# Task sequences of three engines written out as text, and row scaling of the second norm moved to ScalarE for three tiles

## What was changed

`filler()`, `plan()` and the table of durations `took()` are gone. In their place stand three strings with the sequences of TensorE, ScalarE and VectorE, and one with the banks; `orders()` reads them into the same `ORDER`, `BANK` and `FREE`. A letter takes the next task of its stream (within one stream the sequence is fixed), a number repeats the letter before it, and on TensorE `-` holds back the second half of a group of matmuls until `.`, so that other tasks stand between the halves. The strings were found by local search. The row scaling NN of the second norm is done by ScalarE for the tiles 1 to 3 and stays on VectorE for tile 0; the transposing DMAs of those tiles wait for ScalarE accordingly. The loads and stores and the sequence of them are those of before.

```diff
@@ -128,6 +128,7 @@
 
 ON_ACT = ()
 F1A = (0, 1, 2, 3, 4, 5, 6, 7)
+NN_ACT = (1, 2, 3)
 
 
 def eng(x):
@@ -141,6 +142,8 @@
         return "A" if x[1] or "NS" in ON_ACT else "D"
     if k == "F1":
         return "A" if x[1] < 4 and x[2] in F1A else "D"
+    if k == "NN":
+        return "A" if x[1] in NN_ACT else "D"
     return "A" if k in ON_ACT else "D"
 
 
@@ -151,114 +154,6 @@
 
 def group(task):
     return task[:-1] if task[0] in HALVES else task
-
-
-def filler():
...
-def plan():
...
-ORDER, BANK, FREE = plan()
...
+PE_ORDER = (
+    "AT6AT2q4Aq2Aqr2BrBrBrBrBrQBVB2VbV-b.baV-a.bCTaT3bTaT2bTaQbaVbaBcbaQYbd-a.bBaVbC-a.bQ-ab.ScBabaYQ-b.aVbaYbBdabaQbSYaBVQ-ab.C-b.acBbaQ-b.daBbC-a.bQSabBa"
+    "c-b.aAbC-a.bdaT2bYT2aT2bT2SaQ-b.aAbBV-a.baQ-b.aYbcbaVBabdabQaSCBbabcV-ab.aQ-b.ad-b.abYVBabQabCacSbaBQ-ba.d-b.BabC-a.bQYSaBbAcabQ-ab.dBaT2bSTaTbAT2aTbT"
+    "CabQabVabBQc-a.bBaV-b.daYbAaQ-b.abSVabVBabQ-a.bCabAabBcabQ-ab.dBbaCbaQaSYbBC-a.bcabQ-a.bdaBbc-a.bQSababBCadbabCac-ba.bAabcbSaCadbaSc-b.Yad-b.abCSabd-a"
+    ".bcaObaObd-a.bSaObO2abOabO2aObYOabO2aObOaObSOababAN2aN2bN3abNF2-ab.F-a.bFabFabF2-ba.YaFbaGbGbG-a.bGbGabGbG2abFbF2abF2-b.FbaF2baGbG-b.GabGabGabG-ab.Gba"
+    "GbF-ab.F-b.FbaFbFabF2-b.aF-b.bYGbaG2-ba.baGabGbaGbG-ab.GbaF-b.F-b.FbaFbFabFbFabFb2YG2aGaGb2Gb2O2GOGOGO7YO36FOF10GFG2FGFGF2G3F3G5F2GF7GFG5F3GFG3F2G4FGF"
+    "GF3GF3GF2GF2GFG2FGFGF2GFGF2G2F6G5FGF2G2F4G3F2G6F5G2F2G4F2GFG5F2G2FGF3GF3GFG6FGF3G2FGFG10"
+)
+ACT_ORDER = (
+    "X3RXRT6Q2BQEBQEBQEQBEBEBQ2EBEBEuRluRlrurlulrulrulrurlQurlBuErlQurluBrElurlulruQlrBurluErlQurluBlrEurlQurBlERrulQulrBurlEuQRlruBrulElQrurlBurluErlulrul"
+    "rurluQlrulrBEurlulurlQruBlruElrQurlBuEruRl2rurlurluQrluBlruElruQrlulrBurElRQulruBrEluQlBruElrulrQuBlrEurlurlulrulQruZrBluErQlurBlEulrulrulrQulrulruBrE"
+    "lulruQlrulrBulErQulBruElurlQruBlruElrulruQlrBuElrulruQlrBuErlulrulrZurlulrulurlrurlulrulrulrulrulrurlulrurlulrulrulruMlruZlrulrulruMlurNlrNuN2rul2FruF"
+    "lruFlruFlruF2lruFrlFru2lu2rlu2rluruFulF2rulFuF2urlF2urulurul3ruru2rlurluruFulF2urluF2rulFurFuFul2rulurlurlururluruluruFulF2urluF2urluFruF2ul2r2KZK4Mn2"
+    "MKnMn2K2Mn3N4FK2F2NMF3NFN2F2nKFKMn3FN2F2NF3NF80"
+)
+DVE_ORDER = (
+    "x3AxAT2A2t4B4XBXBVBX2Bx2VvVx2vVCT4vT4vyVv3sDcBvc2vYEyvsVCvBvSDcyXvsYvBVcYv2cEyBsSYvXv2VXxBvCXDc2v2BcExvxCvxSBv2yDscAc2vBvCET2vYT5SvTvXAv2VyvsBX2YDcv2X"
+    "Vc2vEBvSCv2Dc2Vyscv2BvEYvVxBvCv2SDc2vxBcyEvxvsCBYvSvDBcxvcAcvET2SvT2BvAT4Cv3VvBDcvyscVcvYEvAvBSVv2Vv2BCAv2DvcBvc2EyvCsBvSYv2DCcfvc2vBEvBDvWSWcvW2vcCBv"
+    "cvWEvyvDcsCWcvScADvWCEWcvSvcYcDEv2ScCcvcEvDc2vOvcOvESOyvOsKO2vOvOKO2vYOvO2KvO2vOSKn4vAvN3vNv5ysYv3G2pGzvGpGzv2pG2vzvpGzv2pzv2pvzGvGv2GvGvyGpvzGvpGzv2p"
+    "zv2pzv2sGpvzvpzGv2YG2v2Gv2GvypzGvGpzv2pzGv2spzv2pv2zpzG2v4YGOyOGOGOG2O2GOsO6YO28N4OFOF3O2FOFON4F2OG3NFGN2GF5NF3G5F2GFG2F4GFG3F2GFG2FGFGFGF2G4FG2F5G2F3"
+    "GF2G2F3GFG3FGF2G2FGFGFG2FGFG3F5GF2GFG5F2G2F5G3FGFGFG2FGF4G2F2G4F2G2F2GF3G2F2GFGFGFGFG3FG2FG10"
+)
+BANKS = (
+    "012345670561234705455561526317657657657657656576767657575767675656567676565667676576576576576565676776575757565656767675756767665757575756756756567676"
+    "675656567677655675757756567575675766576576576576576576576575675675675676567567567567567567567657657657657657676767657675675675756756750162375401623754"
+    "016237540162375401623754016237540162375401641623750416237546027135460271354602713546027135460271354602713546027135460271354602713546027135460271315341"
+    "6531302746513046502741365027413506247135062471350624713506247135062471350624713506"
+)
+
+
+def stream(text):
+    out, n = [], 0
+    for ch in text + " ":
+        if ch.isdigit():
+            n = 10 * n + int(ch)
+            continue
+        out += out[-1:] * (n - 1)
+        n = 0
+        out.append(ch)
+    return out[:-1]
...
+def task_streams():
+
+    late = lambda t: [(t, h * 4 + m) for m in range(4) for h in range(2)]
+    projections = [(t, it) for t in range(1, 4) for t, it in late(t)]
+    first = [(0, m) for m in range(8)]
+    norms = [(t, kc) for t in range(4) for kc in range(8)]
+    blocks = [(t, b) for t in range(4) for b in range(4)]
+    pairs = [(t, p) for t in range(4) for p in range(2)]
+    values = [(0, 3 - b) for b in range(4)] + [(t, b) for t in range(1, 4) for b in range(4)]
+    steps = [(s, f) for s in range(16) for f in range(8)]
+    outs = [(s, tbi, fh) for s in range(16) for tbi in range(4) for fh in range(2)]
+    both = lambda kind, keys: [(kind,) + k + (h,) for k in keys for h in range(2)]
+    one = lambda kind, keys: [(kind,) + k for k in keys]
+    conv = lambda p: [(t, j, p) for t, j in blocks]
+    att = lambda kind, n: [(kind, m) for m in range(n)]
+    ada = [("A", ci) for ci in ADA_HEAD + ADA_MID]
+    paired = [n for n in range(NU) if UNITS[n][2] == 2]
+    pe = {"T": one("T", [k for k in norms if k[0] not in TURN1]), "A": ada, "q": [("Q", 0, m, 0) for m in range(7)], "r": [("Q", 0, m, 1) for m in range(7)],
+          "Q": both("Q", [(0, 7)] + projections), "B": one("QB", first + projections), "V": both("V", values), "C": both("C", conv(0)), "c": both("C", conv(1)), "d": both("C", conv(2)),
+          "S": one("SC", blocks), "Y": one("SA", blocks), "O": [("O", t, b, fh, p) for t, b in blocks for fh in range(2) for p in range(2)], "N": one("N", [k for k in norms if k[0] not in TURN2]),
+          "F": both("F1", steps), "G": both("F2", outs), "a": att("PA", NU), "b": att("PB", PB_END)}
+    act = {"X": one("X", [k for k in blocks if eng(("X",) + k) == "A"]), "R": one("XR", pairs), "T": [("T", 0, kc) for kc in (4, 5, 6, 7, 0, 1, 2, 3) if on_act(("T", 0, kc))], "Q": one("Q", first + projections),
+           "B": one("QB", first + projections), "E": one("QE", first + projections), "u": att("AU", NB), "l": att("AL", NU), "r": att("AR", NU), "Z": att("RS", 4),
+           "K": one("NS", [k for k in blocks if eng(("NS",) + k) == "A"]), "M": one("NR", pairs), "N": one("N", [k for k in norms if on_act(("N",) + k)]), "n": one("NN", [k for k in blocks if eng(("NN",) + k) == "A"]),
+           "F": one("F1", [k for k in steps if on_act(("F1",) + k) or eng(("F1",) + k) == "A"])}
+    dve = {"X": one("X", [k for k in blocks if eng(("X",) + k) == "D"]), "x": one("XN", blocks), "T": one("T", [k for k in norms if not on_act(("T",) + k) and k[0] not in TURN1]),
+           "t": one("TM", [k for k in norms if k[0] == 0 and k[1] > 3 or k[0] in TURN1]), "B": one("QB", first + projections), "V": one("V", values), "C": one("C", conv(0)), "D": one("C", conv(1)), "E": one("C", conv(2)),
+           "c": one("CT", [k + (n,) for k in blocks for n in range(3)]), "S": one("SC", blocks), "Y": one("SA", blocks), "A": ada, "f": [("AF",)], "W": att("W", 8),
+           "O": [("O", t, b, fh, p) for t, b in blocks for fh in range(2) for p in range(2)], "K": one("NS", [k for k in blocks if eng(("NS",) + k) == "D"]), "n": one("NN", [k for k in blocks if eng(("NN",) + k) == "D"]),
+           "N": one("N", [k for k in norms if not on_act(("N",) + k)]), "F": one("F1", [k for k in steps if eng(("F1",) + k) == "D"]), "G": one("F2", outs),
+           "v": att("VA", NB), "p": [("VX", n) for n in paired], "z": [("VZ", n) for n in paired], "y": att("VY", 16), "s": att("VS", 16)}
+    return {"P": pe, "A": act, "D": dve}
+
+
+def orders():
+
+    order = {}
+    for e, text in (("P", PE_ORDER), ("A", ACT_ORDER), ("D", DVE_ORDER)):
+        streams, order[e] = task_streams()[e], []
+        letters, half = stream(text), None
+        for n, ch in enumerate(letters):
+            if ch == "-":
                 continue
+            if ch == ".":
+                order[e].append(half)
+                continue
+            x = streams[ch].pop(0)
+            order[e].append(x)
+            if e == "P" and x[0] in HALVES and not apart(x):
+                half = streams[ch].pop(0)
+                if letters[n + 1:n + 2] != ["-"]:
+                    order[e].append(half)
+        assert not any(streams.values()), [(k, v[:3]) for k, v in streams.items() if v]
+    bank, free, user, banks = {}, {}, {}, iter(BANKS)
+    for x in order["P"]:
         if x == ("PB", 0):
             for b in range(5):
                 user[b] = ("ATT", b)
+        if x[0] in ("PA", "PB") or group(x) in bank:
+            continue
+        bank[group(x)] = b = int(next(banks))
+        free[group(x)] = user.get(b)
+        user[b] = group(x)
     return order, bank, free
 
 
+ORDER, BANK, FREE = orders()
 
 
 def count():
...
@@ -978,7 +547,10 @@
         for t in TURN2:
             sp.wait_ge(p_o, NB)
             for b in range(4):
-                sp.wait_ge(v_ev, VEV[("NN", t, b)])
+                if eng(("NN", t, b)) == "A":
+                    sp.wait_ge(a_ev, AEV[("NN", t, b)])
+                else:
+                    sp.wait_ge(v_ev, VEV[("NN", t, b)])
                 sp.dma_start(out=h2T[t][:, :, b * 128:(b + 1) * 128], in_=xn2[t][:, b, :], transpose=True).then_inc(ld_turn2[t][b], 16)
         for t in range(1, 4):
             for tbi in range(4):
@@ -1367,6 +939,15 @@
                 if t > 1:
```

(22 more changed lines are left out.)

393 lines of the change are left out of this document (removed).

## The computation

```python
h = modulate(rms_norm(x, norm1_g), shift1, scale1)        # shift, scale, gate: silu(c) @ w_ada + b_ada
b_gate, c_gate, u, q, k, v = jnp.split(h @ w_in, IN_SPLITS, axis=-1)
y_conv = b_gate * causal_depthwise_conv(c_gate * u, conv_w)       # 3 taps
q, k = rms_norm(q, q_norm_g), rms_norm(k, k_norm_g)               # by head
y_attn = stick_breaking_attention(q, k, v)
#   z = q k^T / 8;  log_rem = reverse cumulated sum of log(1 - sigmoid(z))
#   a = exp(log_sigmoid(z) + log_rem), strictly causal;  o = a v
mix = jnp.concatenate([rms_norm(y_conv, conv_out_g), rms_norm(y_attn, attn_out_g)], axis=-1)
x = x + gate1 * (mix @ w_out)
h2 = modulate(rms_norm(x, norm2_g), shift2, scale2)
x = x + gate2 * (jnp.square(jax.nn.relu(h2 @ w_ff1)) @ w_ff2)
```

## The kernel as it stood

| | |
|---|---|
| median of 3 runs | 982.16 us (979.63 to 982.75) |
| profiled execution, its time | 980.91 us |
| its span, slowest core (all cores) | 979.4 us (977.0 to 979.4) |
| TensorE matmul busy | 918.7 us, 94%, 4984 matmuls |
| VectorE busy | 683.3 us, 70% |
| ScalarE busy | 554.7 us, 57% |
| chain that ended last, TensorE's share | 83% |
| mean granted TensorE clock, by core | 0.987 to 0.995 |

### One profiled run, no edit

How to read it: one execution, slowest core, us unless ns; L and a number is a source line. 1 busy time by engine, 2 the same in 40 slices (tenths; PEclk the granted TensorE clock), 3 DMA queues, 4 the chain that set the end, 5 groups by cost and what they waited for, 6 DMA issues and landing times.

```text
span 979.4 us, 18356 instructions; the slowest of 8 cores (977.0 to 979.4 us)
## 1 busy us (share of the span) xinstructions
PE 918.7 (94%) x4984; PEld 400.6 (41%) x4984; DVE 683.3 (70%) x1017; ACT 554.7 (57%) x797; POOL 29.5 (3%) x56
## 2 busy tenths in 40 slices
PE   1489999999999999999999999989999999999998
PEld 1234444444444434333333334434444444444443
DVE  1158968777757898938798989976655566665557
ACT  4068889998898987996878872452121111111110
POOL 4000000000000000000000000000000000000000
PEclk9699999999999999999999999999999999999999
DMA  9998202200632176067756556259055052200013
GB/s 180 162 210 189 87 2 45 44 1 16 138 83 48 53 176 117 2 98 127 127 82 101 83 119 215 81 93 163 11 87 86 1 87 39 49 1 1 37 65 158
DMA packets 30238, 84.80 MB, mean 87 GB/s; under 512 B 14784, under 2 KB 16448, under 8 KB 24512
## 3 DMA queue, kind: packets, MB, share of 16 engines
q0 software_dynamic: 7488, 50.33, 31.7%
q1 hardware_dynamic: 22656, 33.28, 11.4%
HBM read 118.73 MB, written 8.39 MB: 130 GB/s over the span
## 4 chain that ended last, share of the span: by engine, by line
PE 83%; DMA 4%; DVE 4%; issue 4%; ACT 3%; POOL 0%; DVEq 0%; ACTq 0%; SPq 0%; another core or an unknown queue 0%; POOLq 0%
PE ps L1225 22%; PE ps L1240 22%; PE ps L1161 8%; PE ps L1205 5%; PE ps L1131 5%; PE ps L1257 4%; PE ps L1294 4%; DMA arena<-w_in 4%; PE ps L1251 4%; PE ps L1275 3%; PE ps L1148 2%; PE ps L1298 1%; ACT arena L1442 1%; ACT arena L1435 1%; PE ps L1191 1%
## 5 line engine op out<-in xcount | busy, mean ns | idle before, releaser
L1225 PE MATMUL ps<-arena 128*128 128x512 bf16 x1024 | 229.7, 381 | 3.1 <-DVE arena L1605 2.5
L1240 PE MATMUL ps<-arena 128*128 128x512 bf16 x1024 | 228.1, 379 | 2.5 <-ACT arena L1401 2.5
L1662 DVE TENSOR_TENSOR arena<-arena 128x1024 bf16<-128x1024 f32 (+3 forms) x160 | 167.9, 1060 | 55.4 <-ACT arena L1442 54.3
L1408 ACT ACTIVATE arena<-ps 128x512 f32<-128x512 f32 x96 | 57.2, 596 | 241.3 <-PE ps L1225 240.1
L1422 ACT ACTIVATE arena<-ps 128x1024 f32<-128x1024 f32 (+3 forms) x160 | 143.6, 898 | 31.9 <-PE ps L1298 23.4
L1225 PEld LDWEIGHTS ps<-arena 128*128 128x128 bf16 x1024 | 98.8, 98 | 124.4 <-issue 11.0
L1240 PEld LDWEIGHTS ps<-arena 128*128 128x128 bf16 x1024 | 98.2, 98 | 121.9 <-issue 7.9
L1442 ACT ACTIVATE arena<-ps 128x1024 f32<-128x1024 f32 (+3 forms) x142 | 124.8, 879 | 23.2 <-PE ps L1257 22.5
L1435 ACT ACTIVATE arena<-arena 128x1024 bf16<-128x1024 f32 (+3 forms) x142 | 129.9, 917 | 10.9 <-DVE arena L1654 6.3
L1622 DVE TENSOR_TENSOR arena<-arena 128x512 bf16<-128x512 f32 x96 | 66.3, 691 | 94.3 <-ACT arena L1408 94.3
L1629 DVE TENSOR_TENSOR arena<-ps,arena 128x512 f32<-128x512 f32 x128 | 88.3, 690 | 24.8 <-PE ps L1240 20.8
(11 more groups left out here) (97 smaller groups left out, 692.9 us busy)
## 6 DMA issues: line engine op xcount, KB each, us to landing
arena<-w_ff POOLq DMA_DIRECT2D x28, 1024.0 KB, 16.0
arena<-w_ada POOLq DMA_DIRECT2D x12, 1024.0 KB, 10.3
arena<-x SPq DMA_DIRECT2D x16, 512.0 KB, 7.0
out<-arena SPq DMA_DIRECT2D x15, 512.0 KB, 2.6
arena<-x SPq DMA_DIRECT2D x3, 2048.0 KB, 9.8
arena<-w_in POOLq DMA_DIRECT2D x4, 1024.0 KB, 57.3
arena<-w_out SPq DMA_DIRECT2D x8, 512.0 KB, 4.4
arena<-w_in POOLq DMA_DIRECT2D x4, 512.0 KB, 29.8
```

What stands on the lines that cost most here:

```text
L1225: last = pe.matmul(bank(BANK[g]), lhsT=ring[base + h][:, kc % 4, ffc * 128:(ffc + 1) * 128], rhs=h2T[t][:, kc, :], start=kc == 0, stop=kc ...
L1240: last = pe.matmul(bank(BANK[g]), lhsT=gT[s % 2][:, ffc, tbi * 128:(tbi + 1) * 128], rhs=ring[base + 2 + h][:, ffc % 4, fh * 512:(fh + 1) ...
L1662: dve.tensor_tensor(out=a_v[A_SLOT[m]][:, :, qlo:512], in0=u_v[U_AT[m]][:, :, qlo:512], in1=r_v[R_AT[n]][:, :, qlo:512], op=ALU.mult).then ...
```

## On the chip

The kernel takes 967.95 us (967.93 to 968.90) against 982.16 us before. Its profiled execution took 967.94 us, and its cores span 962.6 to 965.2 us where they spanned 977.0 to 979.4 us.

A forecast was written before the change was run, and what follows sets the result against it. TensorE was taken to bound the kernel; -4.0 (reordered gaps) - 1.0 (start) - 0.3 (moved scaling) = -5.3 us from 982.2 gave 976.9, and 1.1 us off that gain gave 978.0 us, range 972.5 to 983.5.

The forecast's parts named there:

- That TensorE bounds the kernel: Whole kernel: TensorE's matmuls cover nearly all of 100 to 700 us and all of 700 to 960 us.
- The start: Up to 100 us: two VectorE operations of 0.6 us in the chain after w_in landed; 1.0 us allowed as gain.
- The pool out of which something can be won: TensorE's idle time from 100 to 700 us, in many short waits for ScalarE and VectorE: 19.4 us.
- The share of the pool that a new order takes back: From 100 to 700 us, other work in TensorE's gaps takes back about a fifth of its idle time, 4.0 us.
- The 1.1 us taken off for new waits: Part of the reordered gaps may come back as new waits, so the gain was cut by 1.1 us.
- The move of the scaling: 12 of 16 row scalings, 8.9 us, leave VectorE; 0.3 us gain of its own.
- The strongest way to be slower: Fixed sequences block TensorE: eight more waits of 0.9 us, 7.2 us, giving 989.4 us; slower by over 0.3% had chance 0.12.

## Looking back

### Why the prediction had the direction and missed the size

**The main cause.** The kernel became 14.2 us faster, 982.16 to 967.95 us, because the three new sequences together take away over half of the time that TensorE lost to waits, nearly all of them short ones for ScalarE and VectorE, between the first attention block and the end of the second norm: 23.6 us before, 10.3 us after, 13.3 us less, counted from the distances between its weight loads. Ahead of it another 1.7 us are won and in passages between shapes 1.0 us; the closing feed-forward loses 1.8 us more than before. The moved scaling has no visible part in it. With the scaling put back on VectorE and all else as after, the kernel took 968.32 us, ratio to before 0.9860 (0.9838 to 0.9883), where after has 0.9863 (0.9844 to 0.9881). With the new sequences only up to the end of the attention, and the rest as before, it took 972.41 us, ratio 0.9901 (0.9877 to 0.9925): some 9.7 of the 14.2 us are won by then.

**That TensorE bounds the kernel, and that what can be won is its waits between the loads and the closing feed-forward: right, but for 1.0 us.** The matmuls were the same 4984 in both kernels, and the passages between shapes differed by 1.0 us. The closing feed-forward even lost 1.8 us more in waits than before, 3.0 against 1.2 us.

**The start, for which 1.0 us was allowed because two VectorE operations of 0.6 us stood in the chain after the weights had landed: a gain came, 1.7 us, but from TensorE's own sequence.** The chain still hangs on the first loads, up to 48.8 us before and 44.8 us after. TensorE now has transposes and projections between the conditioning products. With its new sequence alone, and rule-made ones on the other engines, TensorE lost 40.5 us up to the first attention block, as little as after (40.7 us), against 42.4 us before. Which tasks of that sequence do it is not shown.

**The pool out of which something can be won, put at TensorE's 19.4 us of idle time from 100 to 700 us: somewhat too small.** It was read from busy shares. From the distances of the weight loads the pool between the first attention block and the second step of tile 1 was 23.6 us. A busy share counts a matmul in flight as busy, and each is in flight for 379 ns while a new one can start every 216 ns, so a wait under about 0.16 us doesn't show as idle, and a longer one shows too short by as much. That is one reason why the idle time from 100 to 700 us fell by only 6.3 us while the kernel gained 14.2 us.

**The share of the pool that a new order takes back, put at a fifth, 4.0 us: this is the step that failed.** It was 13.3 of 23.6 us, over half; a fifth of the larger pool would still have been only 4.7 us. The fifth was a guess, with no row behind it, and the reasoning was one-sided: a wait of TensorE was taken as something that the neighbouring engines' work imposes, which an order can at best cover with other matmuls. But part of those waits was made by the order on the other engines; how large a part is known for one case only: ahead of feed-forward step 4, the first one of tile 1, TensorE stood still for 2.8 us for the modulation of the second norm. The four row scalings of tile 1 that this hangs on began at 624.5 us and stood between output updates up to 634.1 us, though the sums of squares that they need were finished by 613.8 us, and the store of tile 0, for which they also wait, had landed at 616.0 us. So the first could have run some 8 us earlier on VectorE itself. This row shows it from the side of TensorE, with the wait in brackets, in the kernel before:

```profile
641.64 1.02 PE L1225 MATMUL ps<-arena 128*128 128x512 bf16 x4 [2.48 <-DVE arena L1605]
```

In the kernel after, the scalings begin at 607.0 us and nothing waits there; with the new sequences and the scalings on VectorE they began at 608.3 us, and nothing waited either. With the new sequences up to the end of the attention only, and the scalings back in their old places among the output updates, a wait of 2.5 us stood there again. With that wait gone and the shorter ones around it, the stretch of the output projection and second norm lost 1.4 instead of 5.7 us.

**The 1.1 us taken off for new waits: right in kind, 1.8 us in size.** New waits came in the closing feed-forward, mostly at three places (712, 814 and 938 us) where TensorE passes from the second product back to the first and stands for 0.6 to 0.9 us. They are small beside what was won.

**The move of the scaling, at 0.3 us: not contradicted.** With the new sequences the kernel took 967.95 us with the move and 968.32 us without it, a difference that these runs can't tell from nothing; each ratio to before is known to 0.2%, 2 us. In the old kernel the move alone brought nothing either (981.05 us in one run against 981.1 to 983.15 us): the 2.8 us wait went, and a wait of 2.2 us came 18 us later. ScalarE now did scalings at 1.13 us each in front of the ReLUs that the next product needs, which is the likely cause. VectorE had done them in 0.74 us.

**The strongest way to be slower, new waits behind blocked tasks in fixed sequences, 989.4 us: it did not happen with the three sequences, but does as soon as they don't fit together.** With TensorE's new sequence alone, and the other two made by the old rules, the kernel took 989.99 us, ratio to before 1.0081 (1.0061 to 1.0101). With VectorE's added it took 983.64 us, ratio 1.0021 (1.0011 to 1.0031); with ScalarE's instead 987.01 us, ratio 1.0058 (1.0040 to 1.0076). All three together give 967.95 us. So no share of the gain can be put down to one engine: added last, ScalarE's sequence is worth some 16 us and VectorE's some 19 us, each against a rule-made one. In the Trainium skill, "TensorE: Matmul & The Clock Gate", section "Step-by-step: what each phase is for", it is said that the matmuls stay in program order and only weight loads are pulled ahead. The trace agrees: with TensorE's new sequence alone, matmuls of the attention waited 4.6 us in total, in 7 places, for VectorE's product of the attention weights, and TensorE stood idle each time, as none of the later ones passed.

What stays open is which places of the sequences carry the 9.0 us inside the attention. They are many waits of some tenths of a microsecond, and they were only taken as a whole. That ScalarE's and VectorE's rule-made sequences serve TensorE's new one badly is also partly a matter of those rules, which were made for TensorE's old choices.

### What to carry to other kernels

When one engine is 94% busy, size what a new order can win from the distances between its starts, not from idle time, and don't take a small fraction of it by habit: waits that another engine's order makes are as open to a new order as gaps that could be filled. Look for an operation that feeds the busy engine but stands behind work that nobody waits for; moving it forward on its own engine did as much here as moving it forward on another one. Sequences for several in-order engines are one solution: test and change them together, as TensorE's alone, beside rule-made ones, made this kernel 8 us slower.

### What the runs showed of the hardware

In the kernel before, the wait of 2.8 us in front of the first feed-forward step of tile 1 was followed by a granted clock at half, 1.2 of 2.4 GHz, on cores 0, 5 and 7 only; the other five cores had the same wait and stayed at full. These are the weight loads of core 5 and of core 2 in the kernel before, with the idle time in brackets:

```profile
641.61 0.56 PEld L1225 LDWEIGHTS ps<-arena 128*128 128x128 bf16 x4 [2.94 <-issue]
...
645.06 0.15 PEld L1225 LDWEIGHTS ps<-arena 128*128 128x128 bf16 x1 [0.27 <-issue]
645.49 0.15 PEld L1225 LDWEIGHTS ps<-arena 128*128 128x128 bf16 x1 [0.28 <-issue]
```

```profile
640.97 0.56 PEld L1225 LDWEIGHTS ps<-arena 128*128 128x128 bf16 x4 [2.93 <-issue]
642.16 4.88 PEld L1225 LDWEIGHTS ps<-arena 128*128 128x128 bf16 x24 [0.63 <-issue]
```

On core 5 the loads stand 0.43 us apart for some nine matmuls, on core 2 about 0.2 us. From 643 to 646 us the mean granted clock was 0.52 on core 5 and 1.00 on core 2. It cost cores 0, 5 and 7 a further 1.7 us each, and core 5 was the slowest of all in that execution. The Trainium skill, "TensorE: Matmul & The Clock Gate", section "Wait — 56ns, not 53.3ns?", gives 426.7 ns from start to start for 512 columns at 1.2 GHz and 215.7 ns at 2.4 GHz; the trace agrees, with 427 and 216 ns.

A change between ordinary matmuls and the attention's matmuls with 64 rows or 64 columns costs TensorE time that no view counts as idle: the start after a 512-column matmul comes after 0.522 us instead of 0.216 us, 0.306 us more. There are 163 entries into the attention's matmuls before and 162 after, and 144 and 135 of them follow a 512-column matmul: 144 x 0.306 = 44.1 us before and 135 x 0.306 = 41.3 us after, some three times the whole gain, and the new sequences left most of it as it was. In the Trainium skill, "TensorEngine Tiling (Array Packing)", section "Key Properties", it is said that a change of tiling mode drains the TensorE; the trace agrees, with those 0.306 us.
